# The taps of a 31-tap depthwise convolution on GpSimd: two per-channel-block multiplications, or one with a broadcast weight

## The edit

Per tap, the two `tensor_scalar` of 128 x 272 (one per channel block, each with a per-partition weight) become one `tensor_tensor` of 128 x 544 whose second operand is the weight broadcast along the positions. At tap 0 the bias, which was the second operation of the same `tensor_scalar`, becomes a `tensor_tensor` addition of a broadcast bias. The addition of the other 30 taps stays. Per layer that is 62 + 30 instructions before and 31 + 31 after. Each is now followed by a wait.

```diff
+                wv, bv = (vecs[:, l, VEC[n][0]:VEC[n][0] + VEC[n][1]] for n in ("conv_w", "conv_b"))
+                taps = wv.rearrange("p (j k) -> p j k", j=2)
                 for k in range(CONV_K):
-                    for j in range(2):
-                        dst = cacc if k == 0 else ctmp
-                        ins = g.tensor_scalar(dst[:, j, :], cu[:, j, k:k + T], vcol(l, "conv_w", j * CONV_K + k),
-                                              vcol(l, "conv_b", j) if k == 0 else None, ALU.mult,
-                                              *((ALU.add,) if k == 0 else ()))
-                        if j == 0:
-                            ins.then_inc(s_gl, 1)
-                            link.n += 1
-                        else:
-                            link(ins)
-                    if k:
-                        ins = g.tensor_tensor(cacc[:, :, :], cacc[:, :, :], ctmp[:, :, :], ALU.add)
-                        link(ins) if k < CONV_K - 1 else ins.then_inc(s_conv, 1)
+                    dst = cacc if k == 0 else ctmp
+                    link(g.tensor_tensor(dst, cu[:, :, k:k + T], bc(taps[:, :, k], 2, T), ALU.mult))
+                    ins = g.tensor_tensor(cacc, cacc, bc(bv, 2, T) if k == 0 else ctmp, ALU.add)
+                    link(ins) if k < CONV_K - 1 else ins.then_inc(s_conv, 1)
```

## The program it belongs to

```python
def _conv_group(z, conv_w, conv_b, ln_g, ln_b):
    u = z[..., :CONV_CH] * jax.nn.sigmoid(z[..., CONV_CH:])          # CONV_CH = 256
    u = lax.conv_general_dilated(u, conv_w[:, None, :].astype(u.dtype), window_strides=(1,),
                                 padding=[(CONV_K - 1, 0)], dimension_numbers=('NWC', 'WIO', 'NWC'),
                                 feature_group_count=CONV_CH) + conv_b   # CONV_K = 31
    return jax.nn.silu(_layernorm(u, ln_g, ln_b))

    # per layer
    ya = _attention_group(...)
    yr = _rwkv_group(...)
    yc = _conv_group(zc, conv_w[l], conv_b[l], conv_ln_g[l], conv_ln_b[l])
    h = h + jnp.concatenate([ya, yr, yc], axis=-1) @ w_out[l]
    h = h + _peer(_rms(h, norm2_g[l]), peer_wq[l], peer_keys[l], peer_u[l], peer_v[l])
```

## Where the time went without the edit

| what | value |
|---|---|
| median of 3 runs | 2209.48 us (2207.83 to 2212.23) |
| the profiled execution | 2215.65 us, its span 2213.8 us |
| PE busy | 2033.5 us (92%) |
| DVE busy | 1483.2 us (67%) |
| ACT busy | 958.5 us (43%) |
| POOL busy | 1282.3 us (58%), 667 instructions |
| chain that ended last | PE 58%, POOL 22%, issue 16%, DVE 2% |

### One profiled run, no edit

One profiled execution on the slowest core, in us unless ns is written; L12 is line 12 of the kernel. 1 busy time (PEld: TensorE's weight loads), 2 busy tenths in 40 slices (PEclk: granted clock), 3 DMA queues, 4 the chain that ended last, 5 costly groups with the idle time before them and its releaser, 6 DMA issues.

```text
span 2213.8 us, 44021 instructions
## 1 busy us (share of the span) xinstructions
PE 2033.5 (92%) x16704; PEld 1940.2 (88%) x16704; DVE 1483.2 (67%) x2823; ACT 958.5 (43%) x1622; POOL 1282.3 (58%) x667
## 2 busy tenths in 40 slices
PE   6867699999999999999988667999999999999999
PEld 6856589999999989999988656899999999999998
DVE  1873422996677778878737734249926777887886
ACT  3412235555433445555534222455554333555544
POOL 4797056999766643333136980579996666432330
PEclk9876799999999999999998767999999999999999
DMA  4300035655444488888734000456654444998895
GB/s 157 115 2 1 1 111 166 194 183 183 153 145 150 144 302 314 313 286 321 248 129 134 1 1 2 131 176 187 193 188 143 148 147 147 345 330 301 312 328 172
DMA packets 106239, 387.52 MB, mean 175 GB/s; under 512 B 11792, under 2 KB 12048, under 8 KB 105744
## 3 DMA queue, kind: packets, MB, share of 16 engines
q1 hardware_dynamic: 87696, 318.93, 43.7%
q0 software_dynamic: 18432, 67.12, 8.6%
HBM read 384.95 MB, written 1.05 MB: 174 GB/s over the span
## 4 chain that ended last, share of the span: by engine, by line
PE 58%; POOL 22%; issue 16%; DVE 2%; ACT 1%; DMA 0%; SPq 0%; POOLq 0%; DVEq 0%
PE ps L829 58%; POOL w_lo L530 12%; POOL arena L546 6%; POOL arena L555 4%; DMA arena<-lora_c 0%; DVE h L1689 0%; DVE x L1275 0%; DVE x_lo L1268 0%; DVE h L1688 0%; DVE onehots_j L1263 0%; SPq L495 0%; DVE sel L1575 0%; ACT L689 0%; ACT L688 0%; POOL arena L542 0%
## 5 line engine op out<-in xcount | busy, mean ns | idle before, releaser
L829 PE MATMUL ps<-x_hi,w_hi 128*128 128x240 f32 (+5 forms) x4768 | 1431.1, 324 | 25.3 <-POOL w_lo L530 11.2
L829 PE MATMUL ps<-x_hi,w_lo 128*128 128x240 f32 (+3 forms) x4768 | 1307.7, 274 | 0.0
L530 POOL TENSOR_TENSOR w_lo<-w,w_hi 128x1024 fp32r<-128x1024 f32 x346 | 867.0, 2521 | 499.8 <-ACT w_hi L613 499.6
L829 PEld LDWEIGHTS ps<-x_hi,w_hi 128*128 128x128 f32 x4768 | 906.1, 190 | 75.8 <-POOL w_lo L530 13.2
L829 PEld LDWEIGHTS ps<-x_hi,w_lo 128*128 128x128 f32 x4768 | 910.4, 191 | 0.0
L613 ACT CAST w_hi<-w 128x1024 fp32r<-128x1024 f32 x596 | 624.9, 1049 | 348.6 <-PE ps L829 175.1
L829 PE MATMUL ps<-x_lo,w_hi 128*128 128x240 f32 (+3 forms) x2720 | 756.1, 278 | 0.0
L829 PEld LDWEIGHTS ps<-x_lo,w_hi 128*128 128x128 f32 x2720 | 520.3, 191 | 0.2
L1646 DVE TENSOR_TENSOR w_lo<-w,w_hi 128x1024 fp32r<-128x1024 f32 x250 | 305.8, 1223 | 115.4 <-ACT w_hi L613 114.7
L829 PE MATMUL ps<-arena 64*64 64x64 f32 (+7 forms) x2432 | 185.7, 289 | 86.5 <-ACT arena L727 21.5
L829 PEld LDWEIGHTS ps<-arena 64*64 64x64 f32 (+5 forms) x2432 | 155.8, 182 | 114.0 <-issue 29.0
(11 more groups left out here) (183 smaller groups left out, 1801.3 us busy)
## 6 DMA issues: line engine op xcount, KB each, us to landing
w<-u_c SPq DMA_DIRECT2D x256, 512.0 KB, 3.5
w<-v_c SPq DMA_DIRECT2D x256, 512.0 KB, 5.1
w<-w_c SPq DMA_DIRECT2D x84, 512.0 KB, 3.5
arena<-keys_c SPq DMA_DIRECT2D x2, 1024.0 KB, 6.9
arena<-mix_c SPq DMA_DIRECT2D x2, 632.0 KB, 7.9
h<-h SPq DMA_DIRECT2D x1, 1088.0 KB, 5.2
out<-x SPq DMA_DIRECT2D x4, 256.0 KB, 2.1
arena<-lora_c SPq DMA_DIRECT2D x2, 256.0 KB, 8.0
```

Source lines behind the costliest of these rows:

```text
L530: g.tensor_tensor(low_of(l, n, wlo_t), low_of(l, n, wraw_t), high_of(l, n).bitcast(F32), ALU.subtract).then_inc(s_lo, 1)
L829: return nc.tensor.matmul(out_, lhsT, rhs, start=start, stop=stop, skip_group_check=True)
```

## Timing with the edit

Slower: a run takes 1.2% more time than it did.

| kernel | median us | range us (runs) | ratio to before, 95% interval |
|---|---|---|---|
| before | 2210.86 | 2207.83 to 2215.24 (4) | |
| changed | 2239.19 | 2230.58 to 2245.34 (4) | 1.0124 [1.0077, 1.0171] |

The change made the kernel slower by 1.2%, some 28 us by the medians. The profiled execution of the changed kernel took 2230.58 us, the fastest of its four; that of the kernel before took 2215.65 us, its slowest. Their spans differ by 15.0 us only, so the traces show somewhat less than the medians.

What follows compares the result with a forecast made beforehand. Bound by small-tile hand-over between VectorE and TensorE; the shorter convolution was off the path, and 1.5 us per layer gained from its earlier end offset 1.5 us of longer waits: about zero, so 2208.5 us, between 2203 and 2213.5.

Steps and rivals of the forecast that it cites:

- What bounds the stage: In the RWKV and attention steps: hand-over of small tiles between VectorE and TensorE bounds the kernel, not the convolution.
- The slack: Layer 0, last tap's end to first matmul on its result: 48 us, growing to 64; convolution about 16 us shorter.
- VectorE's waiting for GpSimd: Beside the convolution: VectorE seems to wait for a running GpSimd instruction's end; a pair takes 1.90 us, 0.55 us after it.
- the mean wait: VectorE beside the taps: a random arrival waits 0.53 us before the change, 0.63 us with 1.34 us instructions alone.
- The averaging over random arrivals: VectorE beside the taps: instructions arrive at random moments of GpSimd's work, so waits average 0.53 us, then 0.63 us.
- Fifteen such waits per layer: VectorE beside the taps: an estimated fifteen waits on longer GpSimd instructions cost 1.5 us per layer.
- the earlier end of the convolution: At the end of the taps: it takes away a VectorE wait or two, some 1.5 us per layer.
- The way named to the slow side: In the taps: broadcast multiplication takes 1.91 us or more uninterrupted, lengthening VectorE's waits; about 2215 us; slower by over 0.2%: 0.12.

## Afterwards

### Why the prediction was wrong

**The main cause.** GpSimd's multiplication changed from one operand (`tensor_scalar`) to two (`tensor_tensor`). While a two-operand GpSimd instruction runs, a VectorE instruction with two operands in SBUF mostly stands still until it ends; while a one-operand one runs, it mostly goes on. Of VectorE's additions and multiplications of 128x320 elements, 26 began beside a one-operand GpSimd instruction in the kernel before and took 0.47 to 0.69 us, and 4 beside a two-operand one and took 1.63 to 1.64 us; in the changed kernel all 27 began beside a two-operand one and took 0.86 to 1.54 us. Before, an undisturbed tap had 1.91 us of the free kind and 1.34 us of the blocking kind; after, 1.10 and 1.34 us, both blocking. VectorE's chain of small dependent instructions in the RWKV and attention steps then alternated with GpSimd, and an instruction of 0.49 us mostly took 1.2 to 1.5 us. Over both layers VectorE was busy 39.5 us more in the stages in which GpSimd convolves, and these became 27.0 us longer. With the multiplication made one-operand again (one channel block's weights for both), and nothing else changed in order, count or waits, the kernel took 2203.6 us instead of 2237.3; with the additions one-operand too, 2194.2 us, under the 2210.0 of before. The part of these gains that goes below the kernel before came with a higher granted clock (in layer 0 0.76 and 0.74 against 0.67) and is not explained by VectorE's waiting alone.

The Trainium skill, "SBUF — State Buffer", section "Summary: rules for kernel authors", says that when a VectorE instruction has two SBUF inputs and the GpSimd instruction reads SBUF, the second one to issue fully blocks until the first finishes. By that rule, the trace agrees for GpSimd's `tensor_tensor` (1.50 us against 0.49 us) and not for its `tensor_scalar`, which also reads SBUF and beside which the same VectorE work took 0.47 to 0.54 us in 54 of 81 cases and 0.66 to 0.93 us in the others. The measurement decides.

**What bounds the stage** was said to be the hand-over between VectorE and TensorE, not the convolution. That it is not the convolution is right: counted from the start of layer 0's mixers, the convolution ended 22 us earlier and the mixers 12 us later.

**The slack**, the time from the convolution's end to the first matmul on its result, was to grow from 48 to 64 us by a convolution 16 us shorter. It grew to 82 us: the convolution became 22 us shorter, as the multiplication was priced at the addition's 1.34 us and took 1.10, and the matmul slid 12 us further away. An error of size, on work off the path.

**VectorE's waiting for GpSimd** was named as the one way to the path, but the step from there failed: "VectorE seems to wait for the end of a running GpSimd instruction", whatever the kind. That was read from one pair of rows, in which the longer wait ended with a GpSimd addition; the one-operand multiplications beside it were counted as blocking too, at 0.96 us each. So the change seemed to move the mean wait from 0.53 to 0.63 us, when it turned more than half of each tap from free to blocking. The trace of before had the counter-evidence: a VectorE instruction that started inside a pair of one-operand multiplications took 0.51 us, and the same kind of instruction beside an addition 1.64 us.

**The averaging over random arrivals** failed as well. The forecast took each VectorE instruction as arriving at a random moment of GpSimd's work. In a chain of dependent instructions the next one comes when GpSimd has just begun its own next, so it waits for most of the piece, and it does so almost every time: all 27 instructions counted above were lengthened, by 0.4 to 1.05 us. "Fifteen such waits per layer" of 0.1 us more gave 1.5 us, which the earlier end of the convolution was to give back; the mixers became 12.1 and 14.9 us longer. The earlier end did take a wait away, a pair of VectorE instructions falling from 1.90 to 0.54 us, but that is small beside it. Length does matter there: with the multiplication cut in two pieces, both still two-operand, an instruction behind a half piece took 0.81 us and the kernel 2213.6 us.

**The way named to the slow side**, a broadcast multiplication of 1.91 us or more, did not happen; that instruction became shorter than forecast and blocked all the same. The forecast of 2208.5 us, with 2213.5 as its upper bound, missed 2239.2 us for the cause above.

**Left open.** The four times of the changed kernel lie 15 us apart (2230.58 to 2245.34), those of the all-one-operand one 2 us. That the scatter comes from how the instructions of the two engines fall against each other is likely and was not tested. Nor was it tried whether a two-operand GpSimd multiplication without a broadcast operand blocks alike; the additions, which have none, do. Whether the second operand or the kind of instruction (`tensor_tensor` against `tensor_scalar`) makes the difference was not separated: in all five kernels the two change together.

### What to carry to other kernels

Before making a GpSimd instruction cheaper, look at what VectorE does beside it: in the trace, compare one VectorE instruction with two SBUF operands next to each kind of GpSimd instruction. Fewer and shorter GpSimd instructions off the path can cost more than they save if they take a second operand from SBUF; prefer the one-operand form even where it is slower by itself (1.65 against 1.10 us here), and cut two-operand ones into short pieces where they must stand beside a chain of small VectorE instructions. A rule read from one collision is to be held against a row of every other kind of collision in the trace first.

### What the runs showed of the hardware that was not expected

- A GpSimd `tensor_scalar` of 128x544 takes 1.65 us and a `tensor_tensor` of the same size with a broadcast second operand 1.10 us; with two full operands it takes 1.34 us. Time on GpSimd and hindrance to VectorE go opposite ways.
- Cutting one broadcast `tensor_tensor` of 1.10 us into two of 128x272 (1.24 us together) took 24 us off the whole kernel (2237.3 to 2213.6 us).
- One-operand GpSimd work is not wholly free either: with all taps one-operand, 10 of the 32 VectorE instructions of 128x320 beside it took 0.78 to 0.93 us, the others 0.48 to 0.54 us. With only the multiplication one-operand, a multiplication of 1.65 us took 2.08 us where it ran beside VectorE's 128x320 instructions.
- In the changed kernel, no VectorE instruction with an operand or its result in PSUM (54 began beside a tap instruction) took over 0.03 us more than the shortest of its kind. SBUF-to-SBUF copies, which have one operand, were held up like the two-operand ones: one of 128x16 took 0.95 to 1.19 us instead of 0.17.
